# A transposed copy of the input, fetched ahead of the token rows, at the launch of a two-layer trunk

### Which function is being tuned?

```python
def rmsnorm(x, g):
    xf = x.astype(jnp.float32)
    y = xf * lax.rsqrt(jnp.mean(xf * xf, axis=-1, keepdims=True) + EPS)
    return (y * g.astype(jnp.float32)).astype(x.dtype)
...
    for l in range(DEPTH):                      # 2 layers, x: 256 tokens x 1024, float32
        h = rmsnorm(x, attn_norm_g[l])
        if l < N_A_LAYERS:
            x = x + nsa_mixer(h, nsa_w_in[l], ...)    # begins with proj = h @ w_in
        else:
            x = x + diff_mixer(...)
        h = rmsnorm(x, ffn_norm_g[l])
        x = x + conv_glu_ffn(h, ...)
        if l == N_A_LAYERS - 1:
            k_sh, v_sh = shared_kv(x, kv_norm_g, kv_w)
    return rmsnorm(x, final_norm_g)
```

### What was edited?

The host stores the input a second time, by feature rows. That copy goes into a tile that is not used until later (`xT = qrT`), its transfers come first and between the first weight pieces, and the first high and low parts are made from it. The turns of the input on TensorE are gone; 13 warm-up matmuls run ahead of the first group instead of 14 in two places. The token rows and the identity are fetched behind chunk 1 and ahead of chunk 2; ScalarE squares the tokens after the splits of chunk 1 and ahead of the split of chunk 2.

```diff
+        xT = qrT
...
-            sp.dma_start(ident[:, :], a_ident).then_inc(sem["x0_in"], 16)
-            for t in range(TT):
-                sp.dma_start(x[:, t, 0:D // 2], a_x[0, t]).then_inc(sem[f"x{t}_in"], 16)
+            def load_xT(first, n, name):
+                sp.dma_start(xT[:, 2 * first:2 * first + 2 * n, :].rearrange("p (c k) q -> p c k q", k=2),
+                             a_xT[first:first + n].rearrange("c p k q -> p c k q")).then_inc(sem[name], 16)
...
+                    load_xT(0, 1, "xT01_in")
                     for i in range(4):
+                        if i == 2:
+                            load_xT(1, 1, "xT23_in")
                         sp.dma_start(stage[:, 0, i * w4 // 4:(i + 1) * w4 // 4], a_groups[0][i]).then_inc(
                             sem[("piece0_in", "piece1_in", "piece2_in", "stage0_full")[i]], 16)
-                    for t in range(TT):
-                        sp.dma_start(x[:, t, D // 2:D], a_x[1, t]).then_inc(sem["xr_in"], 16)
+                    load_xT(2, 2, "xT47_in")
...
                 if s == C_FREE:                       # C_FREE is chunk 2
+                    for t in range(TT):
+                        sp.dma_start(x[:, t, :], a_x[t]).then_inc(sem["tok_in"], 16)
+                    sp.dma_start(ident[:, :], a_ident).then_inc(sem["tok_in"], 16)
                     sp.dma_start(vals_flat[:, 0:w4], a_groups[s // 2][s % 2]).then_inc(sem["keys_in"], 16)
...
-            warm_up(8)
-            for t in range(TT):
-                pe_.wait_ge(sem[f"x{t}_in"], 32 - 16 * t)
-                xT_part(x, t, range(KT // 2))
-            warm_up(6)
+            warm_up(13)
...
+            def first_h_hi(ks):
+                for k in ks:
+                    act.wait_ge(sem[("xT01_in", "xT23_in", "xT47_in", "xT47_in")[k // 2]], 16)
+                    act.activation(hA_hi[:, k, :], xT[:, k, :], ACT.Copy, scale=gain(O_AG, k)).then_inc(sem["xT_hi"], 1)
...
-            h_hi(hA_hi, O_AG, 0, ks=range(2))
+            first_h_hi(range(2))
             split_piece(0, 0)
             split_piece(0, 1)
-            h_hi(hA_hi, O_AG, 0, ks=range(2, 4))
+            first_h_hi(range(2, 4))
             split_piece(0, 2)
             split_piece(0, 3)
-            norm(0, x_in)
             for i in (0, 2):
-                h_hi(hA_hi, O_AG, 0, ks=(4 + i, 5 + i))
+                first_h_hi((4 + i, 5 + i))
                 split_piece(1, i)
                 split_piece(1, i + 1)
+            norm(0, x_in)
...
-            dve.wait_ge(sem["square"], TT)
-            dve.memset(blocks[:, :, :, :, NCMP:CP], 0.0)
             for c in range(N_A):
...
                     split(c + 2)
+                if c == 1:
+                    dve.wait_ge(sem["square"], TT)
+                    dve.memset(blocks[:, :, :, :, NCMP:CP], 0.0)
...
-    arrays["x_tiles"] = np.ascontiguousarray(i["x"].reshape(TT, P, 2, D // 2).transpose(2, 0, 1, 3))
+    arrays["x_tiles"] = np.ascontiguousarray(i["x"].reshape(TT, P, D))
+    arrays["xT_tiles"] = np.ascontiguousarray(i["x"].reshape(S, 4, 2, P).transpose(1, 3, 2, 0))
```

More of the change, by code:

```diff
@@ L125, in win_of @@
     return s % 2 if s <= C_DO else (s + 1) % 2
-SEMS = """x0_in x1_in xr_in piece0_in piece1_in piece2_in first_hi first_lo gains_in params_in piece4_in mask_in identb_ready final_in stage0_full stage1_full stage_out0_full stage_out1_full keys_in phi_used
+SEMS = """xT01_in xT23_in xT47_in tok_in piece0_in piece1_in piece2_in first_hi first_lo gains_in params_in piece4_in identb_ready final_in stage0_full stage1_full stage_out0_full stage_out1_full keys_in phi_used
 in_hi in_lo in_used out_hi last_hi out_lo out_used conv_params
@@ L142, with build @@
 x_gain x_gain0 x_gain1 out0_ready out1_ready out1b_ready stored stored1""".split()
-def build(nc, a_x, a_cols, a_ident, a_mask, a_groups, a_phi, a_wo, a_ffn_in, a_ffn_out, a_kv, a_dq, a_do, a_final, a_out):
+def build(nc, a_xT, a_x, a_cols, a_ident, a_mask, a_groups, a_phi, a_wo, a_ffn_in, a_ffn_out, a_kv, a_dq, a_do, a_final, a_out):
     with ExitStack() as ctx:
@@ L384, in _ @@
                     sp.dma_start(cols[:, O_PE:NCOL], a_cols[:, O_PE:NCOL]).then_inc(sem["params_in"], 16)
-                    sp.dma_start(cmask[:, :], a_mask).then_inc(sem["mask_in"], 16)
+                    sp.dma_start(cmask[:, :], a_mask).then_inc(sem["params_in"], 16)
                 for i in PHI_PIECES.get(s, ()):
@@ L477, in xT_part, with project @@
                         last.then_inc(sem["xT_bank"], 1)
-            def project(s0, h_hi, h_lo, out, width, k_tiles, h_waits=None, between=None, early=None):
+            def project(s0, h_hi, h_lo, out, width, k_tiles, h_waits=None, between=None):
                 for half in range(2):
@@ L525, in project @@
                                 last = mm(out[t], h_hi[:, kk, t * P:(t + 1) * P], wl[:, k, :], start=False, stop=kk == 2 * k_tiles - 1)
-                            if kk == 1:
-                                early()
                             continue
@@ L791, in warm_up @@
                     mm(psA[:, 3, 0:P], warm_tile, warm_tile, start=True, stop=True)
-            def x_rest():
-                pe_.wait_ge(sem["xr_in"], 16 * TT)
-                for t in range(TT):
-                    xT_part(x, t, range(KT // 2, KT))
             pe_.wait_ge(sem["warm_tile"], 1)
-            warm_up(8)
-            for t in range(TT):
-                pe_.wait_ge(sem[f"x{t}_in"], 32 - 16 * t)
-                xT_part(x, t, range(KT // 2))
-            warm_up(6)
+            warm_up(13)
             for g, (_, width) in enumerate(GROUPS):
@@ L811, in _ @@
                 project(2 * g, hA_hi, hA_lo, [psA[:, 2 * (g % 2) + t, 0:width] for t in range(TT)], width, 4,
-                        0 if g == 0 else None, (lambda: q_transposes(range(4, 8))) if g == 5 else None, x_rest if g == 0 else None)
+                        0 if g == 0 else None, (lambda: q_transposes(range(4, 8))) if g == 5 else None)
                 if g == 1:
+                    pe_.wait_ge(sem["tok_in"], 48)
                     pe_.wait_ge(sem["proj_act"], 1)
@@ L837, in _ @@
             pe_.wait_ge(sem["identb_ready"], 1)
-            pe_.wait_ge(sem["mask_in"], 16)
+            pe_.wait_ge(sem["params_in"], 32)
             UNITS = [(g, t, m2) for g in range(KVH) for t in range(TT) for m2 in range(2)]
@@ L953, in _ @@
             nsa_scores(3)
-            pe_.wait_ge(sem["params_in"], 16)
+            pe_.wait_ge(sem["params_in"], 32)
             pe_.wait_ge(sem["hidT_ready"], 1)
@@ L1143, in _ @@
             pool.wait_ge(sem["phi_used"], N_PHI)
-            pool.wait_ge(sem["params_in"], 16)
+            pool.wait_ge(sem["params_in"], 32)
             pool.tensor_tensor(gate_valid, gates[:, :, :, 0], cols[:, O_CV:O_CV + TT].unsqueeze(2).to_broadcast([P, TT, HEADS]),
@@ L1224, in h_hi @@
                     if k % 2 == 0:
-                        act.wait_ge(sem["xT_bank"], 4 * inst + k // 2 + 1)
+                        act.wait_ge(sem["xT_bank"], 4 * (inst - 1) + k // 2 + 1)
                         if lo_done:
@@ L1259, in raw_hi @@
                                    scale=gain(O_FG + layer * KT, k)).then_inc(sem["xT_hi"], 1)
+            def first_h_hi(ks):
+                for k in ks:
+                    act.wait_ge(sem[("xT01_in", "xT23_in", "xT47_in", "xT47_in")[k // 2]], 16)
+                    act.activation(hA_hi[:, k, :], xT[:, k, :], ACT.Copy, scale=gain(O_AG, k)).then_inc(sem["xT_hi"], 1)
             def x_in(t):
-                act.wait_ge(sem[f"x{t}_in"], 32 - 16 * t)
-                act.wait_ge(sem["xr_in"], 16 * TT)
+                act.wait_ge(sem["tok_in"], 48)
             def x_new(n):
@@ L1427, in _ @@
             act.dma_start(cols[:, 0:O_PE], a_cols[:, 0:O_PE]).then_inc(sem["gains_in"], 16)
-            act.wait_ge(sem["x0_in"], 32)
-            act.activation(identb[:, :], ident[:, :], ACT.Copy).then_inc(sem["identb_ready"], 1)
             act.wait_ge(sem["gains_in"], 16)
-            h_hi(hA_hi, O_AG, 0, ks=range(2))
+            first_h_hi(range(2))
             split_piece(0, 0)
             split_piece(0, 1)
-            h_hi(hA_hi, O_AG, 0, ks=range(2, 4))
+            first_h_hi(range(2, 4))
             split_piece(0, 2)
             split_piece(0, 3)
-            norm(0, x_in)
             for i in (0, 2):
-                h_hi(hA_hi, O_AG, 0, ks=(4 + i, 5 + i))
+                first_h_hi((4 + i, 5 + i))
                 split_piece(1, i)
                 split_piece(1, i + 1)
+            norm(0, x_in)
             for c in range(N_A):
@@ L1468, in _ @@
                     split(c + 2)
+                if c == 0:
+                    act.activation(identb[:, :], ident[:, :], ACT.Copy).then_inc(sem["identb_ready"], 1)
                 if c == 3:
@@ L1716, in _, with h_lo @@
             n_y = [0]
-            def h_lo(dst, src_hi, off, ks=range(KT), pairs=True):
+            def h_lo(dst, src_hi, off, ks=range(KT), pairs=True, src=None):
```

(15 more changed lines are left out.)

### What did one profiled run look like?

The page is one execution under the profiler, slowest core; times in us unless marked ns, Lnnn a source line. Parts: engine busy times, 40 slices in busy tenths (PEclk is TensorE's granted clock), DMA queues, the critical chain, the costliest instruction groups (busy, mean ns, idle before and its releaser), DMA issues.

```text
span 644.8 us, 10731 instructions
## 1 busy us (share of the span) xinstructions
PE 630.0 (98%) x3614; PEld 528.9 (82%) x3614; DVE 526.0 (82%) x942; ACT 417.9 (65%) x817; POOL 41.9 (6%) x101
## 2 busy tenths in 40 slices
PE   9999989999999999999999999989999999999995
PEld 8998766678888888888887888768988888888894
DVE  4588687857999988888888556877899898888887
ACT  6554577847766666666667464884866666666666
POOL 1100023400000000000012000150000000000000
PEclk9999999999999999999999999989999999999998
DMA  8777050034465555555515544703455555555521
GB/s 313 267 252 277 1 197 2 2 131 163 164 212 188 194 191 196 196 196 196 196 66 196 204 166 170 261 18 127 168 196 197 196 196 189 190 187 192 186 70 66
DMA packets 21456, 109.11 MB, mean 169 GB/s; under 512 B 2608, under 2 KB 2992, under 8 KB 12464
## 3 DMA queue, kind: packets, MB, share of 16 engines
q1 hardware_dynamic: 21136, 108.48, 47.4%
q10 hardware_dynamic: 288, 0.22, 0.1%
HBM read 107.64 MB, written 1.05 MB: 169 GB/s over the span
## 4 chain that ended last, share of the span: by engine, by line
PE 87%; DVE 8%; ACT 2%; issue 1%; DMA 1%; SPq 0%; DVEq 0%; ACTq 0%
PE psU L674 21%; PE psA L463 13%; PE psA L464 13%; PE psA L465 13%; PE psU L679 10%; PE psU L900 2%; PE psA L860 1%; PE psU L885 1%; DVE arena L1819 1%; PE psU L474 1%; DVE arena L2108 1%; PE psU L654 1%; PE psU L653 1%; PE psU L652 1%; DMA stage<-in_w_group 1%
## 5 line engine op out<-in xcount | busy, mean ns | idle before, releaser
L674 PE MATMUL psU<-hA,win_hi 128*128 128x512 f32 x608 | 190.8, 395 | 0.0
L679 PEld LDWEIGHTS psU<-hA,win_lo 128*128 128x128 f32 x608 | 114.2, 188 | 26.6
L679 PE MATMUL psU<-hA,win_lo 128*128 128x256 f32 x608 | 119.4, 278 | 0.0
L1793 DVE TENSOR_TENSOR win_lo<-stage,win_hi 128x1024 fp32r<-128x1024 f32 x86 | 104.9, 1221 | 0.0
L674 PEld LDWEIGHTS psU<-hA,win_hi 128*128 128x128 f32 x608 | 95.3, 189 | 2.8
L1291 ACT ACTIVATE win_hi<-stage 128x1024 fp32r<-128x1024 f32 x89 | 93.3, 1051 | 5.6 <-PE psA L465 5.6
L1819 DVE SCALAR_TENSOR_TENSOR arena<-arena,prm 128x255 f32<-128x255 f32 (+1 forms) x168 | 77.3, 481 | 3.7 <-ACT arena L1303 0.7
L1701 DVE TENSOR_TENSOR win_lo<-stage,win_hi 128x1024 fp32r<-128x1024 f32 (+3 forms) x50 | 55.8, 1153 | 14.6 <-ACT win_hi L1219 14.4
L463 PE MATMUL psA<-wout_hi,act_hi 128*128 128x512 f32 x168 | 65.9, 393 | 0.3
L464 PE MATMUL psA<-wout_lo,act_hi 128*128 128x512 f32 x168 | 65.5, 390 | 0.0
L465 PE MATMUL psA<-wout_hi,act_lo 128*128 128x512 f32 x168 | 65.4, 389 | 0.0
(11 more groups left out here) (315 smaller groups left out, 1135.5 us busy)
## 6 DMA issues: line engine op xcount, KB each, us to landing
stage<-in_w_ffn_in SPq DMA_DIRECT2D x44, 1024.0 KB, 4.8
stage_out<-in_w_ffn_out SPq DMA_DIRECT2D x44, 516.0 KB, 5.0
stage<-in_w_kv SPq DMA_DIRECT2D x8, 1024.0 KB, 4.9
stage<-in_w_dq SPq DMA_DIRECT2D x4, 1024.0 KB, 4.8
stage<-in_w_dout SPq DMA_DIRECT2D x4, 1024.0 KB, 4.9
stage<-in_w_group SPq DMA_DIRECT2D x3, 1024.0 KB, 5.0
stage<-in_w_nsa_out SPq DMA_DIRECT2D x3, 1024.0 KB, 4.8
stage<-in_w_phi SPq DMA_DIRECT2D x2, 1024.0 KB, 5.9
```

Source lines behind the costliest of these rows:

```text
L674: mm(o, win_hi[:, slot, cs], hA[:, k, :, :].rearrange("p a q -> p (a q)"), start=k == 0, stop=False)
L679: last = mm(o[:, 0:S], win_lo[:, slot, cs], hA_hi[:, k2, :], start=False, stop=k2 == KT - 1)
L1793: last = dve.tensor_tensor(win_lo[:, win, cs], stage[:, slot, cs], win_hi[:, win, cs].bitcast(F32), sub)
```

### What were the times without the change?

| what | value |
|---|---|
| time, median of 3 runs | 646.28 us (646.21 to 647.33) |
| the profiled execution: time, span | 646.59 us, 644.8 us |
| PE, DVE, ACT busy | 98%, 82%, 65% of the span |
| mean granted TensorE clock | 0.994 of full speed |
| first matmul of chunk 0 | 7.60 us |
| first matmul of chunk 2; of chunk 3 | 19.38 us; 23.81 us |
| GpSimd's chain for the row scale | 12.65 to 19.32 us |
| eviction of the first group (ACT, line 1453) | 19.84 us, 1.27 us for two tiles |

### Faster or slower?

New time over old: 1.0046, so close to no change.

The changed kernel takes 649.61 us (median of 6 runs, 648.18 to 649.83) against 646.23 us for the kernel before (646.08 to 647.33): ratio 1.0046, 95% interval 1.0033 to 1.0059, or 3.4 us more.

The account below looks back on a forecast made before the run. TensorE, busy for 98% of the span, was taken to set the time; chunk 3, ready near 26.3 us instead of 23.8, costs it 2.4 us net, never given back: 648.6 us, range 646.7 to 650.4.

Parts of the forecast that it names:

- Slower, because the row scale comes too late for chunk 3's split: First group's eviction on ScalarE: it waits for the row scale, chunk 3's split follows; TensorE loses 2.4 us; chance of slower 0.68.
- Chunk 2 starts no earlier than before, near 20.1: Weight chunk 2: 1 MB more ahead, 2.6 us, lands near 17.5, split done near 20.1 us, against a start of 19.38 before.
- The first group starts near 6.0 and ends near 17.5 us: First projection on TensorE: first weight piece lands about 1.6 us sooner, eight turns (0.87 us) gone; end 17.5 instead of 19.4.
- The tokens land near 15.2, squares end near 17.7, GpSimd takes about 5 us and ends near 22.8: Row scale's path: squares end near 17.7 us instead of 12.6, GpSimd's chain near 22.8 instead of 19.3.
- Chunk 3 ready near 26.3, a loss of 2.4 us, 648.6 us in all: After GpSimd's chain: eviction 1.27 us, split 1.58, VectorE about 1.1 behind; chunk 3 ready near 26.3 instead of 23.8.
- Nothing later gives it back: Rest of the kernel after chunk 3: TensorE has no idle time to absorb the 2.4 us net loss.
- The strongest way to the other side: Tokens land by 12.5 us, scale ready in time, 1.6 and 0.87 us kept: 644.0 us; chance of faster 0.15.

### Why was the prediction right, and where its sum was short?

The main cause of the measured 3.4 us is the late row scale. The token rows now go through the queues behind the transposed copy (1 MB) and behind chunk 1, so the last of their squares starts at 16.85 instead of 11.42 us, GpSimd's chain ends at 23.10 instead of 19.32, ScalarE evicts the first group only then, and chunk 3, whose split stands behind that eviction, starts at 27.14 instead of 23.81 us. With that split put ahead of the eviction, and nothing else, the kernel took 647.03 us. With the tokens moved behind chunk 2 as well, so that chunk 2 is in time, it took 645.78, the same as before, although the row scale came as late as ever. Of the 5.43 us by which the squares are late, leaving out three quarters of the copy took back 2.92; the rest belongs to the last quarter and to the tokens' new place, and how it divides was not measured.

- *Slower, because the row scale comes too late for chunk 3's split.* Right, in direction and mechanism. With chunk 2 in time and the row scale late (tokens behind chunk 2) the kernel took 651.40 us; TensorE waited 4.85 us for chunk 3 and ran it at the lower clock. With three quarters of the copy left out, the squares, the eviction and chunk 3 each came 2.9 us earlier and the kernel took 647.71.
- *Chunk 2 starts no earlier than before, near 20.1.* Right (20.72), and this is the second, smaller part. With chunk 3's split ahead of the eviction, the time against the kernel before is 1.0012 with chunk 2 late and 0.9995 with chunk 2 in time: about 1.1 us, the lower clock included, though the two intervals just overlap.
- *The first group starts near 6.0 and ends near 17.5 us.* 6.46 and 18.10. ScalarE's load of its function table (1.28 us), which ran from 1.18 us before, now starts only at 3.69, when the first part of the copy has landed, and the first splits follow it. The eight turns in the group (0.87 us) are gone; waits for the splits of weight pieces (0.32 and 0.41 us) took their place. The earlier end is worth nothing, because chunks 2 and 3 are not there.
- *The tokens land near 15.2, squares end near 17.7, GpSimd takes about 5 us and ends near 22.8.* The tokens were squared from 15.79 on, the squares ended near 18.0, and GpSimd took 5.03 us, to 23.10.
- *Chunk 3 ready near 26.3, a loss of 2.4 us, 648.6 us in all.* The step that was short. The terms it gave (22.8, then 1.27, 1.58 and 1.1) add up to 26.75, not 26.3, a slip of 0.45 (without it the forecast would have been a loss of 2.9 us, 649.2); the later landing and the two squares gave 0.3 more, and chunk 3 was ready at 27.00. Measured: 3.3 us at chunk 3, 649.61 us. The range (646.7 to 650.4) held it.
- *Nothing later gives it back.* Right: near 430 us the changed kernel is still 3.34 us behind.
- *Not forecast:* the 2.6 us without work ahead of chunk 2 brought the granted clock down, and chunk 2 took 5.96 us instead of 4.2. In the changed kernel that hides behind the late chunk 3 (filling the wait left chunk 3 at 27.18 us). It shows when chunk 3 is ready earlier, in the executions in which the clock falls. That it did not spoil the sum is luck: chunk 2 ended at 26.68, only 0.3 us before chunk 3 was ready.
- *The strongest way to the other side needed the tokens by 12.5 us.* Even with 768 KB left out they were squared only from 12.87 us on, and the kernel was still slower than before.

What stays open: with chunk 3 split ahead of the eviction alone, the profiled execution took 649.1 us with the clock down in chunk 2, and five of ten runs took 645.7 to 646.8. That the shorter ones kept the clock in chunk 2 is inferred from their higher mean clock (0.994 to 0.996, against 0.991 in the four longest), not seen in a trace.

### What carries over to other kernels?

Work taken off the busiest engine at the launch is worth only as much as the transfers allow: what is fetched ahead of the input of a small result (here the row scale) delays everything that an in-order engine does behind that result. So ask of each engine's program order which item waits longest, and what needed work stands behind it; moving one split ahead of one eviction took back 2.6 of the 3.4 us. Where two delays end within half a microsecond of each other, the profile of one execution with one of them removed may show almost no gain; the median of several executions can show most of it, when the other delay (here the lower clock) does not come in all of them. And a filling that keeps the clock up must end before the real work is ready, or it becomes a delay itself.

### What did the runs show of the hardware?

- The clock after a short wait differed. The granted clock fell after TensorE had stood still for 2.62 us ahead of chunk 2 and, with three quarters of the copy left out, for 2.0 us ahead of chunk 3. With the wait ahead of chunk 2 filled, TensorE stood still for 1.76 us ahead of chunk 3 and the clock stayed at 1.00. Such a fall costs up to 1.8 us (chunk 2: 5.96 against 4.2 us). Of the two levels, 1.2 and 2.4 GHz, the low one shows as a pace of 0.32 us for a matmul of 384 columns, the high one as 0.17.
- GpSimd's small steps stretch beside VectorE. This is GpSimd's timeline in the changed kernel, while VectorE split chunk 2 from 18.75 to 20.58 us:

```profile
18.62 0.19 POOL L287 TENSOR_TENSOR stat<-stat 128x2 f32<-128x2 f32 x1
...
18.89 0.87 POOL L289 TENSOR_TENSOR stat<-stat 128x2 f32<-128x2 f32 x1
...
19.85 0.78 POOL L291 TENSOR_SCALAR stat<-stat 128x2 f32<-128x2 f32 x1
...
20.98 0.19 POOL L287 TENSOR_TENSOR stat<-stat 128x2 f32<-128x2 f32 x1
```

  A step of 0.19 us takes 0.78 to 0.87 us there. With chunk 3's split also beside the chain, the chain ended at 24.3 us instead of 23.1. The Trainium skill, "SBUF — State Buffer", Terms, says that the two engines share a pair of ports that one of them holds for a whole instruction while the other waits; the trace agrees, with 0.87 beside 0.19 us.
- The queues were slower in their first microseconds: in the changed kernel 279 to 394 GB/s in the fourth to tenth microsecond, 384 to 434 in the twelve after those. Leaving out 768 KB there brought the squares forward by 2.9 us, where 400 GB/s would give 1.9. Two issues of 0.43 us each on SyncE went with those bytes, and the tokens were issued at 4.06 instead of 5.35 us; the run does not tell the bytes from the issues.
